# A decoder layer's first eight projections on the residual ahead of its last norm

### What does this kernel compute?

```python
def layer_norm(x, g, b):
    mu = jnp.mean(xf, -1, keepdims=True)
    var = jnp.mean(jnp.square(xf - mu), -1, keepdims=True)
    y = (xf - mu) * lax.rsqrt(var + LN_EPS)
    return y * g + b

def token_mixer(x, ...):
    (ua, ug, q, kc, vc, ks, vs, kw, vw, g_nsa, g_a, g_b) = jnp.split(x @ w_in, cuts, axis=-1)
    u = ua * jax.nn.sigmoid(ug)
    u_ext = jnp.concatenate([prev, u], axis=1)
    conv = lax.conv_general_dilated(u_ext, conv_w[:, None, :], ...) + conv_b
    ...

def decoder_layer(x, start, past, mix, ffn):
    y, state = token_mixer(x, start, past, *mix)
    x = layer_norm(ALPHA * x + y, ln1_g, ln1_b)
    h = jax.nn.silu(x @ w_gate) * (x @ w_up)
    x = layer_norm(ALPHA * x + h @ w_down, ln2_g, ln2_b)
    return x, state
```

### What was edited?

The residual ahead of the last norm, times that norm's gain, is split into `xr_hi` and `xr_lo` as the blocks come; two more columns hold minus the gain and the norm's bias. Outputs 0 to 7 of the next layer are projected from these. VectorE then corrects each with the mean, the inverse deviation and the two extra columns. The norm itself, and `x_hi` and `x_lo` for the later outputs, are made at the start of the next layer's loop body, between these corrections; the first layer goes the same way with mean 0, inverse deviation 1, gain 1 and bias 0. After the loop a short norm without rounding makes the output. The filler matmuls are gone, and the pages that ScalarE loads are spread from output 6 on.

```diff
-STEADY = {"norm": 29, "block": 2}
+RAW = 2 * KC
+ACT_PAGES = {o: 2 if o < 10 else 1 for o in range(6, EARLY)}
...
 # TensorE
                 for kb in range(KD):
+                    if o == 0:
+                        pe.wait_ge(*raw_lo_ready(layer, kb + 1 - KD))
+                    x_h, x_l = (xr_hi[:, kb], xr_lo(kb)) if o < RAW else (x[0][:, kb], x[1][:, kb])
...
-                    if first == -KD and kb < KD - 1:
-                        for _ in range(STEADY["block"]):
-                            mm(ps_m[:, 0:TOK], hi[:, kb], x_hi[:, kb, 0:TOK], start=True, stop=True)
...
-                for o in range(8):
-                    project_x(layer, o, o, -KD if o == 0 else None)
+                for o in range(RAW):
+                    project_x(layer, o, o, None)
...
-                keep_busy(STEADY["norm"])
...
 # ScalarE, start of the loop body
+                act.wait_ge(*rstd_ready(layer, 0))
+                do(rstd_sb, rstd_ps, ACT.Copy, rstd_copied, wait=False)
+                act.wait_ge(*out_done(layer, 1))
+                chunk_read(0)
+                affine(layer, 0)
+                gate(0)
+                features_rounded(layer, 0)
+                act.wait_ge(*out_done(layer, 2))
+                chunk_read(1)
+                affine(layer, 1)
+                features_rounded(layer, 1)
+                chunk_read(2)
+                affine(layer, 2)
+                gate(1)
+                features_rounded(layer, 2)
+                chunk_read(3)
+                affine(layer, 3)
+                features_rounded(layer, 3)
+                chunk_read(4)
+                gate(2)
...
 # VectorE
+                def unshift_raw(o, sums_at):
+
+                    dve.wait_ge(*out_done(layer, o + 1))
+                    do(v.tensor_copy(sums_at, bank[o % 2][:, TOK:TOKX]))
+                    read_out(o, v.scalar_tensor_tensor(out=fixed_ps, in0=mean_sb, scalar=sums_at[:, 0:1], in1=bank[o % 2][:, 0:TOK],
+                                                       op0=ALU.mult, op1=ALU.add))
+
+                def fix_gate(c):
+
+                    unshift_raw(2 * c, sums_of[:, 0])
+                    do(v.tensor_scalar(sums_of[:, 2, c % 2:c % 2 + 1], sums_of[:, 0, 1:2], 0.5, None, ALU.mult), wait=False)
+                    do(v.tensor_tensor(gate_ps, fixed_ps, rstd_sb, ALU.mult), gate_fixed)
...
+                norm_pair(layer, 0)
+                fix_gate(0)
+                norm_pair(layer, 1)
                 take_u(0)
+                norm_pair(layer, 2)
+                fix_gate(1)
+                norm_pair(layer, 3)
                 take_u(1)
+                for c in range(4):
+                    low_features(c)
+                fix_gate(2)
+                for c in range(4, KD):
+                    low_features(c)
+                take_u(2)
...
+                fix_gate(3)
+                take_u(3)
...
-                convolve(8)
-                take_u(2)
-                convolve(10)
-                take_u(3)
-                convolve(26)
+                convolve(44)
...
-                features_in(layer, 1, lambda c: None)
-                features_norm(layer, low_features)
+                features_in(layer, 1, low_raw)
+                take_variance(layer, 1, sd)
+                dve.wait_ge(*sd_ready(layer, 3))
+                do(v.reciprocal(rstd_ps, sd), rstd_ready)
...
+            for pair in range(KD // 2):
+                norm_pair(DEPTH, pair, copied=False)
```

More of the change, by code:

```diff
@@ L241, in decoder_kernel @@
         sd = sqv[:, 2]
+        rstd_sb = sqv[:, 4]
         sums_of = tile("sums_of", 3, 2)
@@ L249, in decoder_kernel @@
         warm = tile("warm", 1)
+        gb2 = tile("gb2", 2 * KD)
         cst = tile("cst", N_CONST)
@@ L286, in s, with xr_lo @@
             return sm[:, SMALL[name]]
+        def xr_lo(c):
+            return xr_lo_a[:, c] if c < 5 else xr_lo_b[:, c - 5]
         conv_w = s("conv_w").rearrange("p (c w) -> p c w", c=KC)
@@ L400, in decoder_kernel @@
         half_centered = Signal("half_centered", 2)
+        raw_hi_ready = Signal("raw_hi_ready", KD)
+        raw_lo_ready = Signal("raw_lo_ready", KD)
+        sm_free = Signal("sm_free", 1)
+        rstd_ready = Signal("rstd_ready", 1)
+        rstd_copied = Signal("rstd_copied", 1)
+        gate_fixed = Signal("gate_fixed", KC)
+        gate_tanh = Signal("gate_tanh", KC)
+        u_taken = Signal("u_taken", KC)
         x_in = [ctx.enter_context(nc.semaphore(f"x_in{half}")) for half in range(2)]
@@ L532, in lead @@
                             sp.dma_start(resv[:, blocks], xT[:, blocks]).then_inc(x_in[half], 16)
-                    if j == (SLOTS - 1 if first else SLOTS + 1):
-                        wait_alone(*x_ready(layer, 0))
+                    if j == (SLOTS - 1 if first else 0):
+                        wait_alone(*sm_free(layer, 0))
                         small_in.up(sp.dma_start(sm[:], small[bass.ds(layer, 1)].rearrange("a p n -> p (a n)")))
@@ L630, in _ @@
                     low_part(layer, n)
-                pool.wait_ge(*out_read[1](layer, KC))
+                pool.wait_ge(*u_taken(layer, KC))
+                pool.wait_ge(*x_lo_ready(layer, KD))
                 pool.wait_ge(*small_in(layer, 1))
@@ L649, in center_half @@
                     pool.wait_ge(*mean_copied(layer, 2))
+                    pool.wait_ge(*raw_lo_ready(layer, KD))
                     for c in range(SEED, KD, 2):
@@ L677, in start_out @@
                 pe.wait_ge(*out_read[o % 2](layer, o // 2))
-                return bank[o % 2][:, 0:TOKX if O_GU <= o < O_DOWN else TOK]
+                return bank[o % 2][:, 0:TOKX if O_GU <= o < O_DOWN or o < RAW else TOK]
             def project_x(layer, o, j, first):
                 x = (mix_hi, mix_lo) if O_WO <= o < O_GU else (x_hi, x_lo)
-                n = TOKX if O_GU <= o < O_DOWN else TOK
+                n = TOKX if O_GU <= o < O_DOWN or o < RAW else TOK
                 ps = start_out(layer, o)
@@ L955, in _ @@
                 for kb in range(KD):
+                    pe.wait_ge(*x_lo_ready(layer, kb + 1))
                     dst = ps_o[0:24, 0:TOK]
@@ L974, in turn @@
                         pe.wait_ge(*gates_read(layer, 1))
+                        pe.wait_ge(*u_taken(layer, KC))
                     if i >= 2:
@@ L1074, in _ @@
                 for n in range(KD):
-                    project_x(layer, O_WO + n, CH_IN + CH_MIX + n, 0 if n == 0 else None)
+                    project_x(layer, O_WO + n, CH_IN + CH_MIX + n, KD if n == 0 else None)
                     if n == SEED:
@@ L1078, in _ @@
                 for n in range(2 * KF):
-                    project_x(layer, O_GU + n, FIRST_GU + n, KD if n == 0 else None)
+                    project_x(layer, O_GU + n, FIRST_GU + n, 2 * KD if n == 0 else None)
                 for n in range(KD):
@@ L1204, in features_high, with features_raw, affine, features_rounded @@
                 do(x_hi[:, c, 0:TOK], resv[:, c], ACT.Copy, x_hi_ready, wait=False, scale=s("g1")[:, c:c + 1])
+            def features_raw(layer, c):
+                do(xr_hi[:, c, 0:TOK], resv[:, c], ACT.Copy, raw_hi_ready, wait=False, scale=gb2[:, c:c + 1])
+            def affine(layer, pair):
+                act.wait_ge(*normed(layer, pair + 1))
+                for c in (2 * pair, 2 * pair + 1):
+                    do(resv[:, c], resv[:, c], ACT.Identity, x_ready, wait=False, scale=gb2[:, c:c + 1], bias=gb2[:, KD + c:KD + c + 1])
+            def features_rounded(layer, pair):
+                for c in (2 * pair, 2 * pair + 1):
+                    act.wait_ge(*x_ready(layer, c + 1))
+                    do(x_hi[:, c, 0:TOK], resv[:, c], ACT.Copy, x_hi_ready, wait=False)
             def features_root(layer, which):
@@ L1211, in features_root @@
                 act.wait_ge(*var_ready(layer, which + 1))
-                deviation = rstd if which else sd
-                do(deviation, deviation, ACT.Sqrt, sd_ready, bias=eps[:, 0:1])
+                do(sd, sd, ACT.Sqrt, sd_ready, bias=eps[:, 0:1])
             def unit_act(layer, u, part):
@@ L1297, in chunk_read, with gate @@
                     high_part(layer, o + PAIRS)
-                    if EARLY - 2 * PAGES <= o:
-                        load_page(layer, 2, o - (EARLY - 2 * PAGES))
-                for n in range(KC):
+                    for j in range(ACT_PAGES.get(o, 0)):
+                        load_page(layer, 2, j + sum(ACT_PAGES[p] for p in ACT_PAGES if p < o))
+                def gate(n):
+                    act.wait_ge(*gate_fixed(layer, n + 1))
                     if n >= 2:
[L1304 to L1307, removed]
+                        act.wait_ge(*u_taken(layer, n - 1))
+                    do(sig_u[:, n % 2], gate_ps, ACT.Tanh, gate_tanh, wait=False, scale=0.5, bias=sums_of[:, 2, n % 2:n % 2 + 1])
+                act.wait_ge(*rstd_ready(layer, 0))
[18 more added lines that the diff above has]
+                gate(2)
+                chunk_read(5)
```

(104 more changed lines are left out.)

24 lines of the change are left out of this document (13 added, 11 removed).

### Where does the old version spend its time?

How to read it: one execution, slowest core, us unless ns; L and a number is a source line. 1 busy time by engine, 2 the same in 40 slices (tenths; PEclk the granted TensorE clock), 3 DMA queues, 4 the chain that set the end, 5 groups by cost and what they waited for, 6 DMA issues and landing times.

```text
span 1015.1 us, 23330 instructions
## 1 busy us (share of the span) xinstructions
PE 976.8 (96%) x7438; PEld 927.3 (91%) x7438; DVE 600.7 (59%) x1376; ACT 525.6 (52%) x974; POOL 748.8 (74%) x1081
## 2 busy tenths in 40 slices
PE   6999999989999999999999999999899999999996
PEld 6998879868999999999999977998799999999996
DVE  2969765476686555512457895845776765554125
ACT  4352575555656655533454336664556655555345
POOL 7778746525978888898867785644278888888985
PEclk9999999999999999999999999999899999999999
DMA  8985686722556754455457566676134455555543
GB/s 290 304 265 192 193 280 215 266 63 84 175 161 206 249 189 163 158 179 167 132 188 234 168 188 203 232 237 221 43 104 157 147 160 164 165 167 167 170 142 109
DMA packets 78917, 185.09 MB, mean 182 GB/s; under 512 B 9538, under 2 KB 42690, under 8 KB 78530
## 3 DMA queue, kind: packets, MB, share of 16 engines
q1 hardware_dynamic: 70288, 167.03, 50.3%
q10 hardware_dynamic: 8354, 15.59, 4.6%
q0 software_dynamic: 144, 0.89, 0.2%
HBM read 170.90 MB, written 12.57 MB: 181 GB/s over the span
## 4 chain that ended last, share of the span: by engine, by line
POOL 51%; PE 23%; issue 23%; POOLq 1%; ACT 1%; DVE 1%; DMA 1%; ACTq 0%; SPq 0%; DVEq 0%
POOL w_lo L621 45%; PE proj L693 5%; PE proj L695 5%; PE proj L694 5%; POOL hid L645 3%; POOL res L643 3%; PE proj L716 2%; PE proj L714 2%; PE proj L715 2%; DMA res<-xT_in 1%; POOLq L640 0%; POOLq L615 0%; POOL res L652 0%; ACT x_hi L1103 0%; DVE res L1598 0%
## 5 line engine op out<-in xcount | busy, mean ns | idle before, releaser
L621 POOL TENSOR_TENSOR w_lo<-wch,w_hi 128x256 fp32r<-128x256 f32 x940 | 681.6, 760 | 249.2 <-ACT w_hi L1112 249.0
L693 PE MATMUL proj<-x_hi,w_hi 128*128 128x290 f32 (+1 forms) x1248 | 378.4, 303 | 13.9 <-POOL w_lo L621 11.7
L695 PE MATMUL proj<-x_lo,w_hi 128*128 128x290 f32 (+1 forms) x1248 | 371.1, 297 | 0.0
L694 PE MATMUL proj<-x_hi,w_lo 128*128 128x290 f32 (+1 forms) x1248 | 370.0, 296 | 0.0
L1112 ACT ACTIVATE w_hi<-wch 128x1024 fp32r<-128x1024 f32 x235 | 248.0, 1055 | 139.2 <-PE proj L716 80.8
L693 PEld LDWEIGHTS proj<-x_hi,w_hi 128*128 128x128 f32 x1248 | 236.1, 189 | 17.6 <-DVE x_lo L1512 9.8
L694 PEld LDWEIGHTS proj<-x_hi,w_lo 128*128 128x128 f32 x1248 | 236.5, 190 | 0.6
L695 PEld LDWEIGHTS proj<-x_lo,w_hi 128*128 128x128 f32 x1248 | 236.0, 189 | 0.0
L714 PE MATMUL proj<-hid_hi,w_hi 128*128 128x288 f32 x352 | 104.3, 296 | 0.0
L716 PE MATMUL proj<-hid_lo,w_hi 128*128 128x288 f32 x352 | 104.1, 296 | 0.0
L715 PE MATMUL proj<-hid_hi,w_lo 128*128 128x288 f32 x352 | 103.5, 294 | 0.0
(11 more groups left out here) (292 smaller groups left out, 1532.9 us busy)
## 6 DMA issues: line engine op xcount, KB each, us to landing
wch<-weights_in SPq DMA_DIRECT2D x235, 512.0 KB, 3.7
pg<-slc_pages_in SPq DMA_DIRECT2D x128, 128.0 KB, 2.4
pg<-cmp_pages_in SPq DMA_DIRECT2D x96, 128.0 KB, 3.0
wn<-win_in SPq DMA_DIRECT2D x16, 512.0 KB, 5.0
win_out<-wn ACTq DMA_DIRECT2D x4, 2048.0 KB, 8.4
pg<-cmp_pages_in ACTq DMA_DIRECT2D x32, 128.0 KB, 4.1
hid<-w_in SPq DMA_DIRECT2D x2, 1024.0 KB, 5.8
kv_out<-kv ACTq DMA_DIRECT2D x2, 864.0 KB, 3.5
```

The costliest lines, as they stand in the source:

```text
L621: last = nc.gpsimd.tensor_tensor(lo[:, cols], raw[:, cols], hi[:, cols].bitcast(F32), ALU.subtract)
L693: mm(ps, hi[:, kb], x[0][:, kb, 0:n], start=kb == 0, stop=False)
L694: mm(ps, lo[:, kb], x[0][:, kb, 0:n], start=False, stop=False)
L695: last = mm(ps, hi[:, kb], x[1][:, kb, 0:n], start=False, stop=kb == KD - 1)
```

### How fast was the old version?

| what | us |
|---|---|
| time, median of 3 executions | 1015.76 (1015.63 to 1015.79) |
| the profiled execution's own time | 1016.88 |
| its span in the trace | 1015.1 |
| TensorE matmul busy | 976.8 (96%) |
| VectorE busy | 600.7 (59%) |
| ScalarE busy | 525.6 (52%) |
| GpSimd busy | 748.8 (74%) |

### Did it help?

Run time stayed within half a per cent, down by 0.29%.

| | before | changed |
|---|---|---|
| time, median of 11 executions, us | 1015.97 (1014.77 to 1019.68) | 1012.44 (1010.92 to 1015.86) |
| ratio, 95% interval | | 0.9971 (0.9961 to 0.9980) |
| the profiled execution's own time | 1016.88 | 1015.24 |
| its span | 1015.1 | 1013.4 |

The change gains about 3 us, a third of what was forecast. The profiled execution of the changed kernel is one of its longest, so its trace shows the losses at their upper end.

The account below looks back on a forecast made before the run. The prediction took a serial chain, not TensorE, to bound the layer boundary. Gains of 7.5 us at the eighth projection, 1 in layer 0 and 1 in the final norm sum to 9.5, giving 1006.3 us; predicted 1006, range 1001 to 1012.

Parts of the forecast that it names:

- The first projection starts right behind the statistics: Layer boundary: projection 0 starts right behind the last norm's statistics, at about 499.9 us, instead of at 508.2.
- the 4.1 us for which it had idled: Layer boundary: the loop's return may cost VectorE up to the 4.1 us that it idled for "issue".
- Eight projections at 3.1 us each: Layer boundary: eight projections at 3.1 us from 499.9 would end at 524.7, at most 12.4 us gained, once.
- A gain of 7.5 us at the eighth projection: Layer boundary: of at most 12.4 us, 4 lost until the first bank is free and 1 allowed for VectorE leave 7.5.
- VectorE's corrections, which were to set the pace: First eight projections: two corrections, a normed pair and rounding keep VectorE about level with 6.2 us of matmuls; 1 us allowed.
- the chain that was forecast: Layer boundary: statistics, then eight projections at 3.1 us, with VectorE's return and corrections delaying them; 7.5 us gained.
- VectorE's 6.25 us of slack absorb the later convolution: Convolution: taps start later against TensorE, but VectorE's 6.25 us idle ahead of the first rotation should absorb it.
- Layer 0 gains 1 us: Layer 0: fillers go (1 to 2 us), VectorE gets the whole norm and correction work; 1 us gain booked.
- The last norm gains 1 us: Kernel's end: the final norm loses its rounding and table load but crosses the loop's end first; 1 us gain.

### Why the prediction missed

The main cause: the change takes the norm out of TensorE's path at the layer boundary, but that norm had hidden the engines' return to the head of the loop over the layers, and the return takes its place. TensorE stood idle for 4.0 us there, and its first projection behind that ran at the lower clock. With the loop written out the changed kernel takes 0.9877 (0.9855 to 0.9899) of the time before instead of 0.9971, while the kernel before with its loop written out takes 0.9993. So with the loop written out the change gains about 12 us (12.5 by the ratio, 11.4 by the medians of 1016.95 and 1005.58), more than the 9.5 that were forecast; with the loop, 3. The return at the boundary is the largest part of this, 5.3 us, not all of it.

- *The first projection starts right behind the statistics.* This step failed. The return was charged to VectorE alone, up to the 4.1 us for which it had idled; VectorE idled 3.67. TensorE's own return was put at nothing: it stood for 4.0 us without anything to wait for. The trace of the kernel before had the price: TensorE's branch back lasted 3.60 us in it, under the filler matmuls and the norm, and the first projection began 0.35 us behind its end, so that the norm hid the return with little to spare. In the changed kernel it lasted 4.49 us, and the first projection began 0.36 us behind it; a branch that falls through took 0.08 us. The Trainium skill, "Runtime: NRT & Kernel Launch", section "Instruction fetch mechanics", says that a taken branch out of the loaded instructions must fetch its target before the engine goes on. The gap of 4.0 us with the loop, and none without it, agree, and so does a packet of 16 KB on an instruction queue 2.06 us into the branch; that the branch waited for this packet was not shown.
- *Eight projections at 3.1 us each.* The first took 6.2, because the clock fell to 1.2 GHz right behind the 4.0 us of idle time: 2.8 us more than the 3.35 of a full-clock one. With VectorE's low parts cut, with the pages loaded as before, or with VectorE's 0.5x + 0.5 read from PSUM, the gap was the same and the first projection took 4.9, 4.9 and 6.1. The filler matmuls that were taken out had not kept the clock up altogether: it fell in the kernel before too, 0.52 from 509.5 to 513 us. The later seven came every 3.2 us in the kernel before, not 3.1. With the loop written out, and that 0.5x + 0.5 of the gate read from PSUM so that it no longer stood behind GpSimd, the clock stayed at full speed there.
- *A gain of 7.5 us at the eighth projection.* It measured 3.8 (33.7 us behind the statistics instead of 37.5). The 4.0 us of idle time, the 2.8 of the low clock and 0.8 of waiting for a bank that VectorE had still to read stand on top of eight projections at 3.2. VectorE's corrections, which were to set the pace, come in with the 0.8 alone; the return came first. With both changes just told the eighth projection ended 28.4 us behind the statistics, a gain of 9.1: the chain that was forecast is there once nothing returns, with VectorE's part smaller than booked (0.9 us of waiting for banks, and 1.1 for GpSimd's low part).
- *VectorE's 6.25 us of slack absorb the later convolution.* They did not: the slack was used up, TensorE waited 2.6 us instead of 0.8 in a short compression of either layer, and the clock fell there. From the ninth projection to the statistics of the convolution layer 0 took 83.8 us instead of 80.7, layer 1 82.5 instead of 80.6.
- *Layer 0 gains 1 us.* It lost, 6.2 us by its end in the profiled execution, which is one of the longest. The first projection did end 2.0 us sooner, but the eighth ended 2.4 us later: 3.2 us of waits for banks. With VectorE's low parts cut to 16 of 288 tokens those waits were gone and the ratio was 0.9942; loading the pages as before changed nothing (0.9978).
- *The last norm gains 1 us.* Put too low: it gained 2.5 us, from 15.0 to 12.5 behind the last statistics.

What the loop's writing out gives beyond the boundary is not explained. Of some 9 us, 5.3 are the 33.7 that become 28.4, and these are from one execution of the kernel with both changes. The rest cannot be the return at the boundary alone, for part of it lies in layer 0, before any return: that layer ended at 501.7 us with the loop written out, at 499.7 with both changes, and at 506.05 with the loop. But it ended at 501.2 with the loop too, when only the 0.5x + 0.5 read PSUM, so single executions differ by as much. With the loop written out alone, the stretch from the ninth projection to the convolution's statistics comes back to 80.8 us in both layers, 3.0 and 1.7 us shorter, with TensorE's wait there at 1.6 us instead of 2.6 and the clock at 1.00 from 80 to 105 us and from 580 to 610; in the kernel before the same stretch got 1.1 us shorter. Whether VectorE runs ahead because its waits need no register work any more, or because it starts the layer sooner, was not separated.

### What carries over to other kernels?

A long dependent stretch at the end of a loop body may hide the loop's own return; before it is taken away, price the return of every engine that will then have work at the head, not only of the one whose idle time shows it. The trace has the branch as a row of its own, also where other work hides it: here 3.60 us in the kernel before. A stretch of idle time costs its length and, where the clock falls behind it, the slower work that follows: here 4.0 and 2.8 us. And work that moves to an engine with little load on average must be read in the stretch where it lands: VectorE was 59% busy, but had only 6.25 us of slack there.

### What did the runs show of the hardware?

- The branch back to the loop's head lasted 3.60 us on TensorE in the kernel before and 4.49 in the changed one, and 0.08 where it falls through. It left TensorE idle for 4.0 to 4.1 us in every kernel with the changed projections and a loop, VectorE for 3.67 in the changed kernel and ScalarE for 1.14.
- One operation of VectorE from SBUF to SBUF, 0.31 us long, can stand behind the rest of a row of GpSimd operations, not one of them: 3.33 and 3.41 us in rows of eight, 6.62 in a row of sixteen. With its input in PSUM it took 0.46 us all eight times.
